# Cached pages of the odd layer compressed two at a time, at every fourth slot of a projection block

## What was changed

The page of a block is compressed in pairs: after slots 3 and 7, two pages each, where it was one page after slots 1, 3, 5 and 7. The order of the pages, their buffers, their matmuls and the waits in front of each stay. The gate projection calls `beside_out` too.

```diff
                     def beside(s):
-                        if s % 2 == 1:
-                            compress(r, bl, s // 2, 1, 0)
+                        if s % 4 == 3:
+                            for n in range(s // 2 - 1, s // 2 + 1):
+                                compress(r, bl, n, 1, 0)
                         if s == SLOTS - 1 and norm:
...
             def beside_out(m, s):
 
-                if s % 2 == 1:
-                    compress(m // 4, m % 4, s // 2, 6, 32)
+                if s % 4 == 3:
+                    for n in range(s // 2 - 1, s // 2 + 1):
+                        compress(m // 4, m % 4, n, 6, 32)
             projection(CAT0, OUT0, beside_out)
```

## What the kernel has to compute

```python
def compress(rows, w):
    B, L = rows.shape[0], rows.shape[1]
    n = L // CMP_STRIDE                                  # stride 16
    seg = rows[:, :n * CMP_STRIDE].reshape(B, n, CMP_STRIDE, C_KV_HEADS, HEAD_DIM)
    first = jnp.einsum('bnrhd,rh->bnhd', seg, w[:CMP_STRIDE])
    second = jnp.einsum('bnrhd,rh->bnhd', seg, w[CMP_STRIDE:])
    return first[:, :-1] + second[:, 1:]
...
    k_cmp = rms_norm(compress(kc_all, prm['cw_k'][li]), prm['kn_c'][li, 0])
    v_cmp = compress(vc_all, prm['cw_v'][li])
```

## Baseline

| | |
|---|---|
| time, median of 3 runs | 1857.98 us (1856.15 to 1859.75) |
| the profiled execution, its own time | 1857.58 us |
| its span in the profile | 1855.9 us |
| mean granted TensorE clock | 0.984 |
| TensorE busy (matmuls) | 1766.6 us, 95% |
| VectorE, ScalarE busy | 1060.6 us (57%), 841.4 us (45%) |
| share of TensorE in the chain that ended last | 83% |
| compression matmuls (L1654) | 2432 records, from 59.4 to 916.8 us |
| projection matmuls (L1628) | 3 x 3072 records |

### Its profile

One profiled execution on the slowest core, in us unless ns is written; L12 is line 12 of the kernel. 1 busy time (PEld: TensorE's weight loads), 2 busy tenths in 40 slices (PEclk: granted clock), 3 DMA queues, 4 the chain that ended last, 5 costly groups with the idle time before them and its releaser, 6 DMA issues.

```text
span 1855.9 us, 43909 instructions
## 1 busy us (share of the span) xinstructions
PE 1766.6 (95%) x17531; PEld 1605.3 (86%) x17531; DVE 1060.6 (57%) x1782; ACT 841.4 (45%) x1771; POOL 172.7 (9%) x328
## 2 busy tenths in 40 slices
PE   5899999989999999999999899999999999999999
PEld 3799999988888887998987898888988888889998
DVE  2447778766644354443455898754355444465464
ACT  2334444454434343334457554444355455544454
POOL 0000000000000000000000001333332434300000
PEclk9899999999999997999999999999999999999999
DMA  6688777754387945885664456788676888765454
GB/s 210 198 274 269 258 264 257 249 190 124 114 259 233 337 139 200 279 287 191 227 201 147 147 156 185 228 257 274 219 251 204 282 266 273 245 207 174 167 182 138
DMA packets 286182, 406.48 MB, mean 219 GB/s; under 512 B 18520, under 2 KB 222967, under 8 KB 284704
## 3 DMA queue, kind: packets, MB, share of 16 engines
q1 hardware_dynamic: 260400, 320.04, 53.0%
q0 software_dynamic: 25600, 83.91, 13.7%
HBM read 391.43 MB, written 12.45 MB: 218 GB/s over the span
## 4 chain that ended last, share of the span: by engine, by line
PE 83%; DVE 12%; ACT 2%; issue 1%; DMA 1%; SPq 0%; DVEq 0%; ACTq 0%
PE PJ L1628 53%; PE XB L1654 5%; PE XB L2009 4%; PE XB L2021 2%; DVE w_low L1021 2%; PE XB L2095 2%; PE XB L2076 1%; PE XB L1900 1%; PE XB L1743 1%; DVE scr L1040 1%; PE XB L2051 1%; PE XB L1672 1%; PE XB L1703 1%; PE XB L1598 1%; PE XB L1607 1%
## 5 line engine op out<-in xcount | busy, mean ns | idle before, releaser
L1628 PE MATMUL PJ<-xh,w_up 128*128 128x264 f32 x3072 | 924.2, 301 | 40.0 <-DVE w_low L1021 23.8
L1628 PE MATMUL PJ<-xl,w_up 128*128 128x264 f32 x3072 | 877.2, 286 | 0.0
L1628 PE MATMUL PJ<-xh,w_low 128*128 128x264 f32 x3072 | 876.0, 285 | 0.0
L1021 DVE TENSOR_TENSOR w_low<-wring,w_up 128x512 fp32r<-128x512 f32 x768 | 526.2, 690 | 469.2 <-ACT w_up L641 459.0
L641 ACT CAST w_up<-wring 128x512 fp32r<-128x512 f32 x768 | 474.1, 619 | 482.9 <-PE PJ L1628 482.2
L1628 PEld LDWEIGHTS PJ<-xh,w_up 128*128 128x128 f32 x3072 | 583.9, 190 | 74.9 <-issue 41.9
L1628 PEld LDWEIGHTS PJ<-xl,w_up 128*128 128x128 f32 x3072 | 583.9, 190 | 2.0
L1628 PEld LDWEIGHTS PJ<-xh,w_low 128*128 128x128 f32 x3072 | 581.5, 189 | 0.0
L609 POOL DMA_DIRECT2D cring<-in_cache_c_sel_kv_dram x256 | 137.5, 537 | 1409.3 <-issue 1236.8
L868 ACT COPY kcmp<-XB 128x512 f32<-128x512 f32 x80 | 46.8, 586 | 136.7 <-PE XB L2009 136.6
L1331 DVE COPY kcmp<-XB 128x512 f32<-128x512 f32 x80 | 55.3, 692 | 81.3 <-PE XB L2009 80.0
(11 more groups left out here) (312 smaller groups left out, 1506.4 us busy)
## 6 DMA issues: line engine op xcount, KB each, us to landing
wring<-in_w_in_ab_dram SPq DMA_DIRECT2D x144, 512.0 KB, 4.7
cring<-in_cache_c_cmp_kv_dram SPq DMA_DIRECT2D x128, 512.0 KB, 3.7
cring<-in_cache_c_sel_kv_dram POOLq DMA_DIRECT2D x256, 256.0 KB, 3.8
wring<-in_w_in_c_dram SPq DMA_DIRECT2D x112, 512.0 KB, 4.4
wring<-in_w_ple_gate_dram SPq DMA_DIRECT2D x64, 512.0 KB, 4.1
cring<-in_cache_a_kv_dram SPq DMA_DIRECT2D x48, 512.0 KB, 5.0
wring<-in_w_out_ab_dram SPq DMA_DIRECT2D x32, 512.0 KB, 5.3
cring<-in_cache_c_win_kv_dram POOLq DMA_DIRECT2D x64, 256.0 KB, 4.5
```

The lines of the kernel that those rows point to most:

```text
L1021: nc.vector.tensor_tensor(w_low[:, e % NE], raw(e), w_up[:, e % NE].bitcast(F32), ALU.subtract).then_inc(sem("w_lo"), 1)
L1628: ins = nc.tensor.matmul(PJ[(2 * bl + c) % 4][:, 0:T], w[:, e % NE, k, tileT(c)], x[:, kx, :], start=(kx == 0 and w is w_up and x is xh), ...
```

## Forecast, written ahead of the run

The prediction took TensorE to bound the kernel wherever pages are compressed. Halving 128 visits to 64 at 0.37 us each gives 23.7 us less; with a little lost at pair borders and stage ends, 1835 us, from 1831 to 1847.

## Measured

New time over old: 0.9888, so faster.

The changed kernel took 1836.83 us (median of 4 runs, 1834.06 to 1839.53), the kernel before, beside it, 1857.12 us (4 runs, 1856.15 to 1859.75): 20.3 us less. The ratio is 0.9888, with a 95% interval from 0.987 to 0.9907.

What follows compares the result with a forecast made beforehand.

Steps and rivals of the forecast that it cites:

- the borders: Around each visit to pages: TensorE going to the small float32 tiles and back costs 0.21 us, plus 0.16 us once per visit.
- TensorE bounds these stages: Wherever pages are compressed: TensorE is busy throughout, so work taken out of its order shortens the span.
- a second page in a visit: In a visit to pages: a page alone costs 0.81 us, as the second one of a visit 0.44 us.
- 23.7 us come off: First projection, output and gate projections: 128 visits become 64, and 64 x 0.37 us comes off.
- where stages end on VectorE: At stage ends on VectorE, and at borders inside a pair: a little of the gain is lost.
- a weight quarter has four slots: Weight quarter behind a pair's first page: issued at slot 3 instead of 1, four slots until its split, no wait expected.
- The way to the other side: Bursts make weights late, TensorE waits over 1 us in nearly each of 32 blocks: 1870 us; slower by over 0.2%: 0.04.

## Review

### Why the prediction was right: the borders, and what was given back at one stage's end

The forecast was 1835 us, from 1831 to 1847, and 1836.8 us was measured. The main cause of the measured 20.3 us is that TensorE goes to the pages 64 times instead of 128, and each time costs it 0.36 us besides the matmuls. With 128 visits put back and all transfers left in the changed kernel's order the kernel took 1861.1 us, the whole gain lost; with 256 visits and the buffers freed as before it took 1903.9 us, 45.5 us more than the 1858.4 us of the kernel before beside it. For each visit that is 20.3 / 64 = 0.32 us, 23.0 / 64 = 0.36 (the changed kernel was 20.3 us below the kernel before beside it, and the one with 128 visits put back 2.7 above) and 45.5 / 128 = 0.36.

1. **That TensorE bounds these stages, so that its saved time comes off the span: it held.** TensorE's busy time fell by 21.9 us and the span of the profiled execution by 18.1. From the first projection matmul to the transposes behind the 20 blocks of the first projection it took 328.0 us instead of 342.5 (from 53.5 to 381.5, before from 53.9 to 396.4), where 20 blocks at 0.7 us are 14.

2. **That a second page in a visit costs 0.44 us where a page alone costs 0.81: it held, at 0.36 instead of 0.37 for the difference.** A visit of 32 records took 1.04 us in the changed kernel too and one of 48 took 1.48, and 48 projection matmuls between two visits took 6.05 us, which is one border and not two.

3. **That the borders come from going to small float32 tiles and back: by the rows the tile matters, and the type does not.** The kernel before shows it in its chain of waits beside the gate projection. L1607 is a float32 matmul with a full tile of 128 columns, L1654 the compression with 32 columns:

```profile
896.08 0.60 PE XB L1654 x16
896.69 1.66 PE PJ L1628 x12
898.35 0.45 PE XB L1607 x2
898.79 1.46 PE PJ L1628 x12
900.26 0.60 PE XB L1654 x16
900.86 0.64 PE XB L1607 x2
```

   Twelve projection matmuls behind the full float32 tile take 1.46 us, 0.121 each, with no border. Behind the 32-column tiles they take 1.66, and the float32 matmul itself takes 0.64 instead of 0.45. So whatever full tile follows pays 0.2 us, and 0.16 is paid within the visit. The Trainium skill says in TensorEngine Tiling (Array Packing), Key Properties, that "Changing tiling mode (not just tile) drains the TensorE". This trace agrees in that each change costs time, 0.36 us for the way there and back. It is not a wait for the page: in the kernel with 256 visits every second visit waits for no semaphore, and takes 0.38 to 0.39 us like the others. No run here changed the tile's size alone, so the mechanism is read from these rows and not from an experiment.

4. **That 23.7 us come off (64 visits at 0.37 us): the term was about 1 us too large, and a loss at one stage's end was missing from the sum.** The 32 blocks saved 22.4 to 22.7 us. Then TensorE's wait for the 2 MB of `w_ple`, the weights that it needs next at the end of the output projection, grew from 3.5 us to 7.4 in one profile and 6.0 in another. The load is issued behind the second page of the gate projection's first block. Before, the first of these pages had gone out 3.7 us earlier; with pairs, a page, a weight quarter and the second page go out together right ahead of it, and 1.67 us pass between the issues of the two pages. The load went out 4.6 us before TensorE ran out of work (at 814.2, which is its landing at 821.6 less the wait of 7.4) instead of 6.1, and took 12.0 us (10.5 in the second profile) instead of 9.6. Waits of 2.5 to 3.9 us more leave 18.5 to 20.2 us, beside the 20.3 that were measured. The times alone can't tell this from the full 23.7 us: the interval of the first measurement reaches from 17.3 to 24.1 us, and a second one gave 20.1 us. The loss is read from the traces. With the last two blocks of the stage in single pages the wait was 4.4 us, but the time, 1835.3 us to 1836.8, can't be told apart. The prediction had allowed for a little lost "where stages end on VectorE", under 1 us by its own figures (1858.0 less 23.7 is 1834.3, and it said 1835). What TensorE waited for last was a transfer, but VectorE's copy of the compressed sums was late too: it ended 3.1 us after TensorE ran out of work, 1.6 before. With the load of `w_ple` issued earlier TensorE waited for this copy instead, 6.9 us with pairs and 4.6 without, and the kernels took 1834.7 and 1858.9 us, which can't be told from 1836.8 and 1858.4.

5. **That a weight quarter has four slots until its split could start, and no wait comes of the bursts: it was three slots, and only TensorE was spared.** TensorE waited for weights in these blocks no more than before (once, 16.0 us at the start), but ScalarE, which splits them, did: 42 times and 80.4 us between 60 and 400 us, where it had waited for no transfer before. A split needs one of four buffers, which TensorE frees in order. A quarter that is issued after slot 3 holds the weights of slots 2 and 3 of the next block, and its split can start after slot 6. So there are three slots, some 5.5 us (3 x 14.62 / 8), and the quarter is issued behind the first page and takes 5.4 us at the median (4.7 before). Of the reserve of three slots between a split and its matmuls the longest wait used 3.5 us. The chain of waits of the changed kernel shows one such arrival, late in the output projection:

```profile
800.41 6.31 DMA wring<-in_w_out_ab_dram
...
806.82 0.63 ACT w_up L641
```

6. **The way to the other side, 1870 us, with weights late by over 1 us in most blocks: it didn't come.** ScalarE's waits, 3.5 us at the longest, were taken from the reserve and not from TensorE. How far one could go on (all four pages in one visit) wasn't tried.

### What to carry to other kernels

Where small tiles are worked in beside full ones on a TensorE that is never idle, count the visits, not only the matmuls: compare the same piece with one and with two loads of small work in the chain of waits, and the fixed part shows. Gathering them costs buffers that come free later, so look at who waits for transfers afterwards, and above all at the one large load that is issued behind the gathered ones: here it gave back 2.5 to 3.9 of 22.7 us. A change of load order in such a queue can move the wait to whatever then stands behind: with the large load issued earlier, TensorE waited 6.9 us for VectorE's copy instead of 7.4 for the load.

### What the runs showed of the hardware

- A full float32 tile between two rows of fp32r matmuls (the split weights' type) leaves no border behind it (1.46 us for the twelve that follow); 32-column tiles cost 0.16 us within the visit and 0.2 us in whatever follows, for 8, 16, 32 and 48 records alike.
- Executions of one kernel differ with the granted clock: the changed kernel took 1831.7 us at a mean of 0.987 and 1842.2 at 0.981. That is half of the effect studied, so the blocks' own length in the trace (15.33 to 14.62 us) is the sharper measure.
- Issuing a transfer took SyncE mostly 0.39 to 0.47 us, but at times two to three times as long, with pairs and without: 1.17 and 1.43 us for weight quarters in the changed kernel's output projection, 1.57 in the kernel before. What decides it isn't shown. SyncE's timeline, after and then before:

```profile
793.31 1.17 SPq L429 DMA_DIRECT2D wring<-in_w_out_ab_dram  x1
...
800.41 1.43 SPq L429 DMA_DIRECT2D wring<-in_w_out_ab_dram  x1
```

```profile
797.93 1.57 SPq L429 DMA_DIRECT2D wring<-in_w_out_ab_dram  x1
```
